# Silu in place of sigmoid on ScalarE, and one gate product on VectorE, in the feed-forward blocks of an encoder trunk

## The edit

ScalarE's function of the gate is Silu in place of Sigmoid, for both kinds of items. VectorE no longer multiplies the result by the gate itself; and the product with the up part, which was two operations of 128x256 for an item of seven products, is one of 128x512 with rearranged operands. For a plain item one of two operations of 128x512 is left.

```diff
                     act.wait_ge(*made(l, f, f"g_{j}"))
                     act.activation(sgm[:, j % 2, :].rearrange("p (t n) -> p t n", t=TT), sums[:, j % 2, 0:4:3, :],
-                                   ACT.Sigmoid).then_inc(up_copied.sem, 1)
+                                   ACT.Silu).then_inc(up_copied.sem, 1)
...
                         act.wait_ge(*product(l, f, f"up_{j}"))
-                        act.activation(sgm[:, j % 2, :], ps[:, 2 * ((j + 1) % 2), :], ACT.Sigmoid).then_inc(up_copied.sem, 1)
+                        act.activation(sgm[:, j % 2, :], ps[:, 2 * ((j + 1) % 2), :], ACT.Silu).then_inc(up_copied.sem, 1)
...
                 def gated(j):
 
-                    by, s = sgm[:, j % 2, :].rearrange("p (t n) -> p t n", t=TT), sums[:, j % 2]
                     dve.wait_ge(*copied(l, f, f"sig_{j}"))
-                    own.step(tt(by, by, s[:, 0:4:3, :], ALU.mult))
-                    for t in range(TT):
-                        ins = tt(actA[:, j, :, t * P:t * P + P], by[:, t, :].rearrange("p (m n) -> p m n", m=2),
-                                 s[:, 1 + t, :].rearrange("p (m n) -> p m n", m=2), ALU.mult)
-                        if t == 0:
-                            own.step(ins)
-                    raised(ins, made(l, f, f"act_{j}"))
+                    raised(tt(actA[:, j, :, :].rearrange("p m (t n) -> p t m n", t=TT),
+                              sgm[:, j % 2, :].rearrange("p (t m n) -> p t m n", t=TT, m=2),
+                              sums[:, j % 2, 1:3, :].rearrange("p t (m n) -> p t m n", m=2), ALU.mult), made(l, f, f"act_{j}"))
                     conditioned(j)
...
                     if not seven((l, f), j):
                         dve.wait_ge(*copied(l, f, f"sig_{j}"))
-                        own.step(tt(sgm[:, parity, :], sgm[:, parity, :], ps[:, bank, :], ALU.mult))
                         raised(tt(actA[:, j, :, :], sgm[:, parity, :], ps[:, bank + 1, :], ALU.mult), made(l, f, f"act_{j}"))
```

## The program it belongs to

```python
def swiglu(h, w13, w2):
    g, u = jnp.split(h @ w13, 2, axis=-1)
    return (jax.nn.silu(g) * u) @ w2

x = x + 0.5 * gate * rmsnorm(swiglu(h, ffn_w13[l, 0], ffn_w2[l, 0]), norm_w[l, 1])
...
```

## Baseline

| | |
|---|---|
| time, median of 3 runs (lowest to highest) | 2660.58 us (2659.18 to 2662.57) |
| the profiled execution's own time | 2659.74 us |
| its span | 2658.0 us |
| mean granted TensorE clock | 0.992 |
| busy: TensorE, VectorE, ScalarE | 95%, 70%, 19% |
| chain that ended last: TensorE, VectorE, DMA | 68%, 20%, 5% |

### Profiler output for the unedited kernel

The page is one execution under the profiler, slowest core; times in us unless marked ns, Lnnn a source line. Parts: engine busy times, 40 slices in busy tenths (PEclk is TensorE's granted clock), DMA queues, the critical chain, the costliest instruction groups (busy, mean ns, idle before and its releaser), DMA issues.

```text
span 2658.0 us, 70008 instructions
## 1 busy us (share of the span) xinstructions
PE 2535.3 (95%) x31413; PEld 1900.4 (71%) x31413; DVE 1853.8 (70%) x3096; ACT 515.3 (19%) x1052; POOL 240.9 (9%) x372
## 2 busy tenths in 40 slices
PE   7999999999998999999999999999999999999998
PEld 6984877877775555599589758787777755556993
DVE  4886455677785866489879875556787758664876
ACT  1000232122221332110010011321322223321000
POOL 6100101000101101010000010010010011110000
PEclk9999999999999999999999999999999999999999
DMA  9985433322326543397577654422322274425643
GB/s 359 325 292 174 135 122 104 108 87 92 114 89 224 173 166 107 132 323 257 192 269 247 221 178 147 137 104 78 125 89 85 87 249 167 174 100 181 203 159 127
DMA packets 239004, 445.34 MB, mean 168 GB/s; under 512 B 8920, under 2 KB 103702, under 8 KB 238704
## 3 DMA queue, kind: packets, MB, share of 16 engines
q1 hardware_dynamic: 224016, 395.60, 42.8%
q0 software_dynamic: 12960, 38.98, 4.6%
q10 hardware_dynamic: 1728, 6.29, 0.6%
HBM read 422.88 MB, written 17.96 MB: 166 GB/s over the span
## 4 chain that ended last, share of the span: by engine, by line
PE 68%; DVE 20%; DMA 5%; issue 3%; ACT 2%; SPq 1%; POOL 1%; DVEq 0%; POOLq 0%; ACTq 0%
PE ps L1230 67%; DVE scratch L2505 11%; DVE scratch L2511 4%; DMA ring<-in_ffn_w 4%; DVE scratch L2508 1%; DVE ring L2505 1%; DVE gbc L2511 1%; DMA ring<-in_w_in 1%; DMA scratch<-acs_scratch 1%; PE ps L1259 1%; DVE scratch L2943 1%; DVE x L2511 0%; DMA acs_scratch<-scratch 0%; ACT scratch L2149 0%; PE ps L1947 0%
## 5 line engine op out<-in xcount | busy, mean ns | idle before, releaser
L1230 PE MATMUL ps<-scratch 64*64 64x32 f32 (+6 forms) x15928 | 790.0, 246 | 69.6 <-DVE scratch L2505 38.0
L1230 PEld LDWEIGHTS ps<-scratch 64*64 64x64 f32 (+2 forms) x15928 | 639.4, 142 | 254.6 <-issue 114.1
L1230 PE MATMUL ps<-hT,ring 64*64 64x256 f32 (+3 forms) x8096 | 787.4, 357 | 10.1 <-issue 3.1
L1230 PEld LDWEIGHTS ps<-hT,ring 64*64 64x64 f32 (+2 forms) x8096 | 638.8, 155 | 90.3 <-issue 17.5
L2505 DVE TENSOR_TENSOR scratch<-scratch 128x256 f32<-128x256 f32 (+4 forms) x627 | 368.8, 588 | 110.5 <-ACTq L2313 31.8
L1230 PE MATMUL ps<-ring,hT 64*64 64x256 f32 (+2 forms) x2816 | 422.0, 420 | 5.4 <-DVE scratch L2511 2.6
L1230 PE MATMUL ps<-ring,scratch 128*128 128x512 f32 x864 | 394.2, 594 | 3.2 <-DVE scratch L2508 1.3
L1230 PEld LDWEIGHTS ps<-ring,hT 64*64 64x64 f32 (+1 forms) x2816 | 227.3, 149 | 141.7 <-issue 114.9
L1230 PEld LDWEIGHTS ps<-ring,scratch 128*128 128x128 f32 x864 | 158.2, 190 | 173.2 <-issue 166.6
L2505 DVE TENSOR_TENSOR scratch<-scratch,ps 128x512 f32<-128x512 f32 (+2 forms) x394 | 201.8, 512 | 107.1 <-PE ps L1230 79.1
L2511 DVE SCALAR_TENSOR_TENSOR scratch<-scratch,ccol 128x1024 f32<-128x1024 f32 x120 | 155.5, 1296 | 12.3 <-DMA scratch<-in_ada_w 7.9
(11 more groups left out here) (248 smaller groups left out, 1757.0 us busy)
## 6 DMA issues: line engine op xcount, KB each, us to landing
ring<-in_w_in SPq DMA_DIRECT2D x56, 2048.0 KB, 8.9
ring<-in_ffn_w SPq DMA_DIRECT2D x88, 1024.0 KB, 7.7
scratch<-in_ada_w SPq DMA_DIRECT2D x66, 1024.0 KB, 9.4
ring<-in_ffn_w SPq DMA_DIRECT2D x80, 512.0 KB, 5.5
ring<-in_w_branch_mamba SPq DMA_DIRECT2D x8, 2048.0 KB, 7.9
scratch<-acs_scratch POOLq DMA_DIRECT2D x24, 512.0 KB, 6.0
scratch<-fill_scratch SPq DMA_DIRECT2D x16, 512.0 KB, 8.7
ring<-in_w_branch_rwkv SPq DMA_DIRECT2D x4, 2048.0 KB, 11.2
```

What stands on the lines that cost most here:

```text
L1230: return pe.matmul(o, lhsT, rhs, start=start, stop=stop)
```

## On the chip

Change in run time: -0.73%.

The changed kernel takes 2643.28 us (median of 4 runs, 2637.44 to 2646.79) beside 2660.88 us for the kernel before (median of 4 runs): a ratio of 0.9927, with a 95% interval of 0.9912 to 0.9942, so 17.6 us less. The profiled execution took 2643.59 us; its span is 2641.9 us, 16.1 us less than that of before.

The account below looks back on a forecast made before the run. TensorE was taken to bound the two feed-forward blocks where the change acts most, except when waiting for VectorE. Gains of 14 us from the middle blocks' waits and 1 us from the others made 15 us: 2645.5 us, range 2639.5 to 2653.

Parts of the forecast that it names:

- Less VectorE work, 0.92 us for each item: In each of 35 seven-product items, gate products of 1.61 us become one operation of 0.69 us: 0.92 us less.
- The saving adds up from item to item: In each middle feed-forward block VectorE hardly idles, so ten items give 9.2 us, against about 8 us of waits.
- 14 of the 15.7 us of TensorE's waits in the middle blocks vanish: In the second and third block, TensorE's waits sum to 15.7 us, of which 14 us were counted as gain.
- The first and the last block give 1 us: TensorE's waits there are 1.4 and 1.5 us; 1 us of these 2.9 us was counted as gain.
- The rival, tables loaded anew for every item: ScalarE reloads tables each item, 1.28 us on VectorE's chain: about 2670 us; chance of slower by over 0.2%: 0.04.
- ScalarE's function keeps its 0.63 us: ScalarE's operation on the gate keeps its shape, so its time was predicted to stay 0.63 us.

## Review

### Why the prediction was right, and where its sum was not

The main cause of the 17.6 us: VectorE does 0.92 us less for an item, and in the two middle feed-forward blocks TensorE waits for VectorE's chain. With these 0.92 us of VectorE work put back behind each item's product, 0.16% of the gain of 0.73% was left and the second block took 224.2 us again, as in the kernel before (224.3; with the change 218.9). With the change in the two middle blocks alone the whole gain was there (ratio 0.9922 beside 0.9927).

- *Less VectorE work, 0.92 us for each item.* Right. Each item of the second block stands about 0.92 us further ahead of the kernel before than the item in front of it (0.84, 1.76, ... 6.36 us), because 1.61 us of products became 0.69 us.
- *The saving adds up from item to item.* Right, but only up to TensorE's last wait in the up items of a block. The prediction set ten items, 9.2 us, against each block's waits. Before the last wait lie seven items in the second block, and eight with a plain one in the third: 6.4 and 8.1 us. These 14.5 us are nearly all of the 14.9 us that the two blocks gave. What VectorE saved behind the last wait moved nothing: in the second block its distance rose from 6.36 to 7.28 us at the next item, while TensorE's stayed at 6.4 us.
- *14 of the 15.7 us of TensorE's waits in the middle blocks vanish.* This step failed, and terms that the sum did not hold made up for it. Counted from the start of the second block to the end of the third, 16.1 us of waits fell to 7.3 us, so 8.8 us of them vanished. As TensorE moves ahead it meets VectorE's chain again, at 1.11 and 1.28 us of wait in the second block and 2.70 us in the third. There one item followed the one in front of it on VectorE 16.75 us later, more than the up to 15 us that the prediction set for an item.
- *What was left out: the clock behind a wait.* Before, TensorE ran at half speed for some us behind three waits, of 2.19, 2.19 and 3.98 us. Two products that take 3.67 us behind a wait at full speed took 5.31, 5.31 and 6.47 us: 6.1 us lost in all. After, one such stretch was left, with 5.01 us: 1.3 us lost. That gave 4.8 us.
- *What was left out: the edges of a wait.* Each wait costs TensorE 0.27 us beyond its recorded length (two products around a wait of 1.11 us took 4.95 us, two without a wait 3.57 us). In the up items five of ten waits vanished, 1.4 us. With the 8.8 us of waits and the 4.8 us of clock that is 15.0 us, beside 14.9 us in the two blocks.
- *The first and the last block give 1 us.* In the profiles the first block gave 1.5 us and the last nothing. The kernel outside the two middle blocks moved by -1.7 to 4.3 us in single executions, so this is not shown either way; without the change there the ratio was no different.
- *The rival, tables loaded anew for every item.* It did not come: line 2164, ScalarE's function of the plain items, has three table loads instead of two over the whole kernel, and no other line has more. The third, at 36.1 us, falls into ScalarE's idle time before the first block.
- *ScalarE's function keeps its 0.63 us.* Right: 630 ns for both functions, and with Sigmoid kept beside the new product the ratio was 0.9913 against 0.9927. The page "ScalarE activation tables: per-element evaluation and per-set limits" of the Trainium skill (section "What a function is on this engine") states that with the same operands the instruction costs the same whichever table is read; the trace agrees.

The forecast of 2645.5 us was 2.2 us from the measured time, but the nearness is in part luck, for errors of opposite sign met: 5.2 us too much from waits, 4.8 us of clock and 1.4 us at the edges of waits not counted.

### What to carry to other kernels

Where a fast engine waits for a slower one's chain, look for the last wait of the stage, and count what the chain saves ahead of it: here that was 14.5 us, beside 14.9 us that the two middle blocks gave, while the sum of the waits was no measure of it and savings behind the last wait moved nothing. A product with a function's own argument (gate times sigmoid) is worth giving to an engine that evaluates the function anyway and is mostly idle, as here ScalarE, which was busy for 20% of the span. When a wait of the matrix engine is shortened, read the granted clock behind it too: it gave a third of what the recorded waits and the clock gave together.

### What the runs showed of the hardware that was not expected

TensorE's granted clock fell behind some waits and not behind others of the same length. In the kernel before it stayed at 1.00 (2.4 GHz) behind a wait of 2.48 us and fell to half (1.2 GHz) behind two of 2.19 us. The first product behind the wait of 2.48 us and behind the first of 2.19 us, where the mean of 0.65 holds both levels:

```profile
1215.54:1217.43 1.89, 1.89 (x17) 1.89 (x18) 1.77 (x3) 0.01 (x1) 0.00 (x0) 1.00 0.04 9
1230.50:1233.32 2.82, 2.82 (x16) 2.82 (x17) 1.99 (x4) 0.63 (x1) 0.00 (x0) 0.65 0.53 205
```

Behind the same product of the third block it fell after a wait of 2.70 us in the changed kernel, and did not after one of 2.71 us in the changed kernel with Sigmoid in place of Silu, where the windows read (wait, first and second product):

```profile
1475.78:1478.49 2.71, 0.01 (x1) 0.00 (x1) 2.61 (x4) 0.00 (x0) 0.00 (x0) 1.00 1.03 414
1478.49:1480.38 1.89, 1.89 (x17) 1.89 (x17) 1.77 (x3) 0.01 (x1) 0.00 (x0) 1.00 0.46 189
1480.38:1482.16 1.78, 1.78 (x18) 1.78 (x17) 1.03 (x2) 0.61 (x1) 0.00 (x0) 1.00 0.05 9
```

Each such stretch cost 1.3 to 2.8 us in these traces. What decides whether the clock falls is not shown. The same kernel's executions differed by up to 13 us (2657.11 to 2670.51 for the kernel before); how much of that is the clock was not tested.
